# Retention layer of a decoder trunk: two half sums made earlier, another order in the first head, other output banks, and low parts one tile later

## The chip, the cores and the metric

The kernel runs on one core of a Trainium2 chip. The metric is the device time of one execution in microseconds (us). Engines are named as in the profile: PE is the matrix engine, DVE, ACT and POOL are the vector, scalar and GpSimd engines, SP issues the loads.

## What is computed

A trunk of two layers over 512 tokens of 1024 features, all in fp32. Layer 0 holds a retention between two SwiGLU feed-forward blocks, layer 1 a sparse attention between two more; the change concerns the retention alone and the blocks' ends next to it.

```python
def reference(x, ...):
    for layer in range(DEPTH):
        x = x + 0.5 * swiglu(rmsnorm(x, norm_ffn1[layer]), ...)
        h = rmsnorm(x, norm_mix[layer])
        x = x + retention(h, ...)        # layer 0; layer 1: dsa_attention
        x = x + 0.5 * swiglu(rmsnorm(x, norm_ffn2[layer]), ...)

def retention(h, w_in, w_out):           # 4 heads, dk 256, dv 512
    q, k, v, g = split(h @ w_in)
    q, k = rotate_pairs(q, cos, sin), rotate_pairs(k, cos, sin) * dk ** -0.5
    out = causal product of q, k, v with a decay per head
    out = out * rsqrt(mean(out * out) + eps)          # per head
    return (silu(g) * out) @ w_out
```

## The kernel before, in words

Everything stands in one function, `build`, with one block of code per engine; each is an order written out by hand, and the engines are tied by semaphores (`wait_ge`, `then_inc`). The loop `for s, kind in enumerate(SUBLAYERS)` runs over six stages: ffn, ret, ffn, ffn, dsa, ffn. The stream x lies in SBUF as eight tiles of 128 features by 512 tokens (`x_res`).

**Parts.** A product of fp32 operands is made of three matmuls, so every operand is split into a high part, which ACT copies with rounding (`part_hi`, `xn_hi`, `s_hi`), and a low part, which DVE makes as the operand minus its high part (`part_lo`, `xn_lo`, `s_lo`). There are four places for weight parts, used in turn: a part may be written once PE has used the one four before it (`ret_part_used`). `stream_hi` and `stream_lo` (L1041, L1546) make the parts of a tile of x for the next stage.

**Seven products in place of eight.** The products of values and gates, and those of a feed-forward block, are made in a Strassen-like scheme: x and the weights are cut in quarters, and PE makes the seven products x11w11, S1T1, S2T2, x12w21, S3T3, S4w22, x22T4 (`group_product`, L2577) of sums S of x quarters and sums T of weight quarters. DVE makes S1 to S4 (`make_s1` L1893, `make_s2`, `make_s4`, `make_s3`) in four 128x256 pieces each, S1 from a copy of x22 that ACT has scaled (`sum_part`, L1254); ACT and DVE split them (`sum_hi` L1257, `sum_lo` L1886, `s3_hi`, `s3_lo`). The sums T are added in place in the four weight quads (`add_quads`, L1951).

**A head.** PE projects q and k (`project`), makes x11w11, then the key scores (`key_scores`, L2601, which need q and k rotated by DVE, `rotate` L1938), then the other six products, then the head's results. For heads 1 and 2 it also makes the output product of the head before, between k and x11w11 (`head_out`, L2634): eight tiles d, each into the PSUM bank that `head_out_bank` (L622) names, which DVE adds to `x_res` (`update_head`, L2045). The banks repeat, so d waits for the update of d - 4, and x11w11 (banks 0, 1) waits for all eight (L2662).

**The end.** After head 3 PE makes the output product of head 2, then that of head 3 (eight tiles of 12 matmuls). DVE does `update` (L1566) and `stream_lo` for each tile, POOL squares each updated tile and adds it to `square_sum` (L888, L891) for the next norm. Then PE begins the next feed-forward block with its rest tiles, which need `part_lo` of `rest_raw` (L1530), split at d = 6 by ACT and at d = 7 by DVE.

## Time and profile before

| | us |
|---|---|
| median of 3 runs | 1993.64 (1992.08 to 1993.95) |
| the profiled execution | 1991.8 |
| its span, first to last instruction | 1990.0 |
| PE busy | 1954.5 (98%) |
| DVE busy | 1451.5 (73%) |
| ACT busy | 886.7 (45%) |
| POOL busy | 217.8 (11%) |
| retention stage, about | 361 to 755 |

The span lies inside the profiled execution's own time; the 1.8 us between them are before the first and after the last instruction. A timeline row gives the start, the duration, the engine and line, the operation, the count and, in brackets, how long the engine had sat idle before it and on whom. The ends of matmuls are modelled: on an unbroken stretch they start 0.227 us apart while each shows 0.39 us.

### The profile page before, as it was taken

How to read it: one execution, taken by the hardware profiler on the slowest of the kernel's cores; microseconds unless marked ns; L12 is line 12 of the kernel's file. 1: busy time of each engine (PE TensorE's matmuls, PEld its weight loads, DVE VectorE, ACT ScalarE, POOL GpSimd, SP SyncE). 2: the span in 40 equal slices, each digit the busy share in tenths (PEclk: the TensorE clock that was granted, in tenths of full speed). 3: DMA queues.
4: the chain of work that ended last, by engine and by line, in shares of the span. 5: the costliest groups of instructions: out<-in, count | busy, mean ns of one | idle time of the engine just before them, and what ended most of it. 6: DMA issues, size and time to landing. Idle time of an engine off the chain costs nothing.

```text
span 1990.0 us, 23578 instructions
## 1 busy us (share of the span) xinstructions
PE 1954.5 (98%) x9152; PEld 1611.6 (81%) x9152; DVE 1451.5 (73%) x1838; ACT 886.7 (45%) x1240; POOL 217.8 (11%) x163
## 2 busy tenths in 40 slices
PE   8999999999999999999999999999999999999998
PEld 7788888777777877888888888888897888888886
DVE  7999953776666858999944799984358769989732
ACT  5544632352424434555621545562158445555510
POOL 0000011100000013000011000002136340000021
PEclk9999999999999999999999999999999999999999
DMA  4234132331313130243132324223222014222221
GB/s 170 85 106 148 46 114 76 140 132 43 133 42 133 61 131 21 85 144 110 59 105 71 127 105 149 85 67 109 96 86 85 1 43 166 89 85 100 102 95 65
DMA packets 76189, 189.53 MB, mean 95 GB/s; under 512 B 4144, under 2 KB 12336, under 8 KB 73008
## 3 DMA queue, kind: packets, MB, share of 16 engines
q1 hardware_dynamic: 76080, 188.04, 27.1%
q8 instruction: 73, 1.20, 0.3%
q14 instruction: 36, 0.29, 0.0%
HBM read 185.92 MB, written 2.10 MB: 94 GB/s over the span
## 4 chain that ended last, share of the span: by engine, by line
PE 86%; DVE 9%; issue 2%; ACT 2%; SPq 0%; DMA 0%; POOL 0%; DVEq 0%; ACTq 0%
PE bank L2376 12%; PE bank L2378 12%; PE bank L2377 12%; PE bank L2368 11%; PE bank L2370 11%; PE bank L2369 11%; PE bank L2595 2%; PE bank L2596 2%; PE bank L2597 2%; PE bank L2621 2%; PE bank L2476 2%; DVE part_lo L1530 1%; PE bank L2849 1%; PE bank L2606 1%; PE bank L2794 1%
## 5 line engine op out<-in xcount | busy, mean ns | idle before, releaser
L1014 ACT ACTIVATE part_hi<-quad_w 128x1024 fp32r<-128x1024 f32 x280 | 293.3, 1064 | 278.0 <-PE bank L2378 195.1
L1530 DVE TENSOR_TENSOR part_lo<-quad_w,part_hi 128x1024 fp32r<-128x1024 f32 x280 | 329.9, 1217 | 25.3 <-ACT part_hi L1014 25.0
L2368 PE MATMUL bank<-gated_hi,out_hi 128*128 128x512 f32 x704 | 274.8, 390 | 0.0
L2370 PE MATMUL bank<-gated_hi,out_lo 128*128 128x512 f32 x704 | 274.0, 389 | 0.0
L2369 PE MATMUL bank<-gated_lo,out_hi 128*128 128x512 f32 x704 | 273.9, 389 | 0.0
L2376 PE MATMUL bank<-part_hi,s_hi 128*128 128x512 f32 x640 | 252.5, 394 | 3.0 <-DVE part_lo L1530 3.0
L2378 PE MATMUL bank<-part_hi,s_lo 128*128 128x512 f32 x640 | 249.4, 390 | 0.0
L2377 PE MATMUL bank<-part_lo,s_hi 128*128 128x512 f32 x640 | 249.1, 389 | 0.0
L2376 PE MATMUL bank<-part_hi,xn_hi 128*128 128x512 f32 x608 | 238.1, 392 | 8.0 <-DVE part_lo L1530 7.9
L2378 PE MATMUL bank<-part_hi,xn_lo 128*128 128x512 f32 x608 | 237.3, 390 | 0.0
L2377 PE MATMUL bank<-part_lo,xn_hi 128*128 128x512 f32 x608 | 237.3, 390 | 0.0
L1677 DVE TENSOR_TENSOR quad_w<-quad_w,quad_w 128x1024 f32<-128x1024 f32 x160 | 188.4, 1215 | 1.4 <-DMA quad_w<-w_ffn_in 0.4
L1568 DVE SCALAR_TENSOR_TENSOR x_res<-bank,x_res 128x512 f32<-128x512 f32 x40 | 27.5, 689 | 214.9 <-PE bank L2370 214.8
L1039 ACT ACTIVATE part_hi<-quad_w 128x1024 fp32r<-128x1024 f32 x84 | 87.6, 1059 | 156.4 <-PE bank L2370 103.9
L2370 PEld LDWEIGHTS bank<-gated_hi,out_lo 128*128 128x128 f32 x704 | 132.1, 188 | 27.7
L2369 PEld LDWEIGHTS bank<-gated_lo,out_hi 128*128 128x128 f32 x704 | 132.2, 188 | 27.2
L2368 PEld LDWEIGHTS bank<-gated_hi,out_hi 128*128 128x128 f32 x704 | 132.2, 188 | 27.0
L2376 PEld LDWEIGHTS bank<-part_hi,s_hi 128*128 128x128 f32 x640 | 120.2, 188 | 27.7 <-issue 4.0
L2376 PEld LDWEIGHTS bank<-part_hi,xn_hi 128*128 128x128 f32 x608 | 114.5, 188 | 33.5 <-DVE part_lo L1530 6.4
L2378 PEld LDWEIGHTS bank<-part_hi,s_lo 128*128 128x128 f32 x640 | 120.1, 188 | 25.3
L2377 PEld LDWEIGHTS bank<-part_lo,s_hi 128*128 128x128 f32 x640 | 120.3, 188 | 23.8
L1042 ACT ACTIVATE xn_hi<-x_res,gains 128x512 fp32r<-128x512 f32 x48 | 34.3, 722 | 232.3 <-DVE x_res L1568 217.9
(298 smaller groups left out, 3513.2 us busy)
## 6 DMA issues: line engine op xcount, KB each, us to landing
quad_w<-w_ffn_in SPq DMA_DIRECT2D x80, 1024.0 KB, 7.3
out_raw<-w_ffn_out SPq DMA_DIRECT2D x64, 704.0 KB, 4.1
quad_w<-w_ret_in SPq DMA_DIRECT2D x14, 1024.0 KB, 7.5
rest_raw<-w_ffn_in SPq DMA_DIRECT2D x32, 256.0 KB, 4.9
quad_w<-w_ret_in SPq DMA_DIRECT2D x16, 512.0 KB, 5.5
quad_w<-w_ret_out SPq DMA_DIRECT2D x8, 1024.0 KB, 5.6
w_raw<-w_dsa SPq DMA_DIRECT2D x7, 1024.0 KB, 4.8
x_res<-x_in SPq DMA_DIRECT2D x8, 256.0 KB, 6.5
```

The costliest lines, as they stand in the source:

```text
L1014: nc.scalar.activation(in_four(part_hi[part_slot(h)]), source, copy).then_inc(part_hi_made, 1)
L1039: nc.scalar.activation(ret_part_bufs(kind, h, i)[0], source, copy).then_inc(ret_hi_made, 1)
L1530: nc.vector.tensor_tensor(in_four(part_lo[part_slot(h)]), source, in_four(part_hi[part_slot(h)]).bitcast(FP32), ALU.subtract)\
L1677: nc.vector.tensor_tensor(quad_half(to, half), quad_half(to, half), quad_half(other, half), ALU.add).then_inc(sums_made, 1)
L2368: mm(to, w_hi_of[:, at:at + width], hi, start=start, stop=False)
L2369: mm(to, w_hi_of[:, at:at + width], lo, start=False, stop=False)
L2370: return mm(to, w_lo_of[:, at:at + width], hi, start=False, stop=stop)
L2376: mm(to, hi, in_four(part_hi[slot])[:, :, part], start=start, stop=False)
L2377: mm(to, hi, in_four(part_lo[slot])[:, :, part], start=False, stop=False)
L2378: return mm(to, lo, in_four(part_hi[slot])[:, :, part], start=False, stop=stop)
L2476: done = nc.tensor.transpose(tile(bank[6 + n], 2 * m + t), tile(from_[t], 2 * n + m), identity[:, :])
L2595: mm(bank[to + t][:, :], hi, w_hi_of, start=k == 0, stop=False)
```

## The change

1. **S1 and S2 earlier.** The scaled copies of x22 go to a place of their own (`ret_sum_part`), three of them ahead of the split of the first q weights on ACT, in the last turn of the feed-forward block, the fourth behind the last `stream_hi`. DVE makes three of the four pieces of S1 and of S2 right behind the split of the first q weights, before the update of the last tile; the fourth of each after the diagonal. S2 lies in `ret_s2`, the place that q rotated takes later, so S4 and the low part of S2 must come before the q rotation.
2. **The first head's order.** DVE splits both parts of x11w11 before the rotary tables are scaled, makes S4, the low part of S2 and the first sum T, and only then rotates q and k together; S3 comes behind the low parts of S2T2, and the low part of S4 late. ACT splits the first product before it copies the broadcast, and the high parts of S2T2 and x12w21 come ahead of those of S3.
3. **Banks.** For the output products of heads 0 and 1 `head_out_bank` gives 0, 1, 4, 5 in place of 4, 5, 0, 1; x11w11 then waits for six updates, and S1T1 (banks 4, 5) for all eight.
4. **The end.** `stream_lo` of a tile stands behind the update of the tile after it, and the split of the first rest part ahead of the update of tile 6, in place of tile 7.

```diff
+    ret_s2 = at("ret_s2", post + 8192, SUM)
+    ret_sum_part = at("ret_sum_part", post + 12288, SUM)
...
+        if h < RET_HEADS - 2:
+            return (0, 1, 4, 5)[d % 4]
         return ((4, 5, 2, 3) if h == RET_HEADS - 2 else (4, 5, 0, 1))[d % 4]
...
+        def scaled_copy(s, k):
+
+            nc.scalar.activation(cols(ret_sum_part, k, HALF_SEQ), cols(x_res, HALF_CHUNKS + k)[:, HALF_SEQ:],
+                                 copy, scale=gain(s, HALF_CHUNKS + k)).then_inc(x22_scaled, 1)
...
+                    if d == CHUNKS - 1 and not last and SUBLAYERS[s + 1] == "ret":
+                        for k in range(HALF_CHUNKS - 1):
+                            scaled_copy(s + 1, k)
...
+                    scaled_copy(s + 1, HALF_CHUNKS - 1)
...
-                for k in range(HALF_CHUNKS):
-                    nc.scalar.activation(cols(sum_part, k, HALF_SEQ), cols(x_res, HALF_CHUNKS + k)[:, HALF_SEQ:],
-                                         copy, scale=gain(s, HALF_CHUNKS + k)).then_inc(x22_scaled, 1)
-
...
-                        sum_hi(0, 4)
+                        sum_hi(0, 7)
+                        act.wait_ge(ret_lo_made, ret_part("k", 0, 1) + 1)
                         sum_hi(1, 8)
+                        product_hi(h, 0)
                         copy_broadcast(("norm", s), ret_r_norm)
-                        product_hi(h, 0)
                         sum_hi(3, 12)
                     elif h < RET_HEADS - 1:
...
+                    product_hi(h, 2)
                     if h == 0:
+                        product_hi(h, 3)
                         s3_hi()
-                    product_hi(h, 2)
                     copy_product(h, 1, p5, p5_copied)
-                    product_hi(h, 3)
+                    if h > 0:
+                        product_hi(h, 3)
                     product_hi(h, 4)
                     product_hi(h, 5)
...
+        def first_s1(s, k):
+
+            dve.wait_ge(x22_scaled, HALF_CHUNKS * sums_before(s) + k + 1)
+            nc.vector.scalar_tensor_tensor(
+                cols(s_raw[0], k, HALF_SEQ), cols(x_res, k)[:, HALF_SEQ:], gain(s, k),
+                cols(ret_sum_part, k, HALF_SEQ), ALU.mult, ALU.subtract).then_inc(s_made, 1)
+
+        def first_s2(s, k):
+
+            dve.wait_ge(s_made, 13 * sums_before(s) + (k + 1 if k < HALF_CHUNKS - 1 else 2 * k + 1))
+            nc.vector.scalar_tensor_tensor(
+                cols(ret_s2, k, HALF_SEQ), cols(x_res, k)[:, :HALF_SEQ],
+                minus_gains[:, bass.ds(s * CHUNKS + k, 1)],
+                cols(s_raw[0], k, HALF_SEQ), ALU.mult, ALU.add).then_inc(s_made, 1)
...
+                            dve.wait_ge(ret_lo_made, ret_part("q", 0, 1) + 1)
+                            for k in range(HALF_CHUNKS - 1):
+                                first_s1(s + 1, k)
+                            for k in range(HALF_CHUNKS - 1):
+                                first_s2(s + 1, k)
...
-                        dve.wait_ge(s_made, 13 * m + 4 + k + 1)
+                        dve.wait_ge(s_made, 13 * m + 8)
                         nc.vector.scalar_tensor_tensor(
                             cols(s_raw[3], k, HALF_SEQ), cols(x_res, HALF_CHUNKS + k)[:, :HALF_SEQ],
-                            gain(s, HALF_CHUNKS + k), cols(s_raw[1], k, HALF_SEQ), ALU.mult, ALU.add)\
+                            gain(s, HALF_CHUNKS + k), cols(ret_s2, k, HALF_SEQ), ALU.mult, ALU.add)\
                             .then_inc(s_made, 1)
...
-                make_s1()
-                make_s2()
+                first_s1(s, HALF_CHUNKS - 1)
+                first_s2(s, HALF_CHUNKS - 1)
                 sum_lo(0, 1)
+                split_ret("g", 0, 0)
+                split_ret("g", 0, 1)
                 dve.wait_ge(r_ready, broadcast_count(("norm", s)))
...
-                    rotate(h, "q")
                     if h == 0:
                         make_s4()
                         sum_lo(1, 2)
-                        first_sum(h, 0)
-                        first_sum(h, 1)
+                        both_halves(h, 0)
+                        dve.wait_ge(s_lo_made, 7 * m + 2)
+                    rotate(h, "q")
+                    if h == 0:
+                        pass
                     elif inner:
...
+                    product_lo(h, 2)
+                    if h == 0:
+                        make_s3()
+                    both_halves(h, 2)
+                    product_lo(h, 3)
+                    if h == 0:
+                        s3_lo()
+                    add_product(h, "S2T2", p1_copied, u2, u2_made, p1)
+                    product_lo(h, 4)
                     if h == 0:
                         sum_lo(3, 3)
-                        make_s3()
-                    product_lo(h, 2)
-                    both_halves(h, 2)
-                    if h == 0:
-                        s3_lo()
-                    product_lo(h, 3)
-                    add_product(h, "S2T2", p1_copied, u2, u2_made, p1)
-                    product_lo(h, 4)
                     make_v(h)
...
-                    if d == CHUNKS - 1:
+                    if d == CHUNKS - 2:
                         rest(s + 1, 0)
                     dve.wait_ge(ret_part_used, ret_part("o", h, d // 2) + d % 2)
                     if d % 2 == 0:
                         dve.wait_ge(head_half_done, CHUNKS // 2 * h + d // 2 + 1)
                     update(s, d, head_out_bank(h, d), 1.0)
-                    stream_lo(s + 1, d)
+                    if d > 0:
+                        stream_lo(s + 1, d - 1)
+                stream_lo(s + 1, CHUNKS - 1)
             else:
...
-                        pe.wait_ge(head_updated, CHUNKS * h)
+                        pe.wait_ge(head_updated, CHUNKS * h - 2)
...
+                    elif h < RET_HEADS - 1:
+                        pe.wait_ge(head_updated, CHUNKS * h)
```

Before, on DVE, at the start of the retention, behind the diagonal of the norm: S1, S2 and the low part of S1, and, behind the rotation of q, what stands before that of k (`s_raw_61` is S1, `s_raw_62` S2, `s_raw_64` S4, `s_hi` and `s_lo` their parts):

```order
L1898 SCALAR_TENSOR_TENSOR s_raw_61<-x_res,gains,sum_part 128x256 [waits x22_scaled,ret_lo_made]
L1898 SCALAR_TENSOR_TENSOR s_raw_61<-x_res,gains,sum_part 128x256 [waits x22_scaled] x3
L1907 SCALAR_TENSOR_TENSOR s_raw_62<-x_res,minus_gains,s_raw_61 128x256 [waits s_made,ret_lo_made]
L1907 SCALAR_TENSOR_TENSOR s_raw_62<-x_res,minus_gains,s_raw_61 128x256 [waits s_made] x3
L1890 TENSOR_TENSOR s_lo_65<-s_raw_61,s_hi_69 128x1024 [waits s_hi_made,s_made]
...
L1917 SCALAR_TENSOR_TENSOR s_raw_64<-x_res,gains,s_raw_62 128x256 [waits s_made,ret_part_used]
L1917 SCALAR_TENSOR_TENSOR s_raw_64<-x_res,gains,s_raw_62 128x256 [waits s_made] x3
L1890 TENSOR_TENSOR s_lo_66<-s_raw_62,s_hi_70 128x1024 [waits s_hi_made,s_made]
L1543 TENSOR_TENSOR part_lo_83<-quad_w_75,part_hi_79 128x1024 [waits ret_hi_made]
L1969 TENSOR_TENSOR quad_w_75<-quad_w_75,quad_w_76 128x4x256 [waits ret_lo_made,ret_quad1_loaded]
L1543 TENSOR_TENSOR part_lo_84<-quad_w_75,part_hi_80 128x1024 [waits ret_hi_made]
L1969 TENSOR_TENSOR quad_w_75<-quad_w_75,quad_w_76 128x4x256 [waits ret_lo_made,ret_quad1_loaded]
```

Now, the same stretch (`ret_s_169` is S2):

```order
L1599 SCALAR_TENSOR_TENSOR s_raw_61<-x_res,gains,ret_sum_part 128x256 [waits x22_scaled]
L1606 SCALAR_TENSOR_TENSOR ret_s_169<-x_res,minus_gains,s_raw_61 128x256 [waits s_made]
L1925 TENSOR_TENSOR s_lo_65<-s_raw_61,s_hi_69 128x1024 [waits s_hi_made,s_made]
L1557 TENSOR_TENSOR part_lo_83<-quad_w_75,part_hi_79 128x1024 [waits ret_hi_made]
L1557 TENSOR_TENSOR part_lo_84<-quad_w_75,part_hi_80 128x1024 [waits ret_hi_made]
L2077 TENSOR_TENSOR rot_cos<-rot_cos,ret_r_norm 128x512 [waits rotary_loaded,r_ready]
L2078 TENSOR_TENSOR rot_sin<-rot_sin,ret_r_norm 128x512
L1933 SCALAR_TENSOR_TENSOR s_raw_64<-x_res,gains,ret_s_169 128x256 [waits s_made,ret_part_used,vector_step]
L1933 SCALAR_TENSOR_TENSOR s_raw_64<-x_res,gains,ret_s_169 128x256 [waits s_made] x3
L1925 TENSOR_TENSOR s_lo_66<-ret_s_169,s_hi_70 128x1024 [waits s_hi_made,s_made]
L1985 TENSOR_TENSOR quad_w_75<-quad_w_75,quad_w_76 128x4x256 [waits ret_lo_made,ret_quad1_loaded] x2
L1960 TENSOR_TENSOR ret_temp<-bank,rot_cos 128x512 [waits ret_part_used,s_lo_made]
```

Six pieces of S1 and S2 are gone from here (three of each stand before the last update of x), and the q rotation (six instructions from the last row on) now stands directly before the k rotation.

Before, on DVE, the last tiles of the last head's output product (`part_lo_85<-rest_raw_100` is the low part that the next feed-forward block begins with):

```order
L1568 SCALAR_TENSOR_TENSOR x_res<-bank,x_res 128x512 [waits ret_part_used]
L1548 SCALAR_TENSOR_TENSOR xn_lo<-x_res,gains,xn_hi 128x512 [waits xn_hi_made]
L1568 SCALAR_TENSOR_TENSOR x_res<-bank,x_res 128x512 [waits head_half_done,ret_part_used]
L1548 SCALAR_TENSOR_TENSOR xn_lo<-x_res,gains,xn_hi 128x512 [waits xn_hi_made]
L1530 TENSOR_TENSOR part_lo_85<-rest_raw_100,part_hi_81 128x1024 [waits part_hi_made]
L1568 SCALAR_TENSOR_TENSOR x_res<-bank,x_res 128x512 [waits ret_part_used]
L1548 SCALAR_TENSOR_TENSOR xn_lo<-x_res,gains,xn_hi 128x512 [waits xn_hi_made]
L1530 TENSOR_TENSOR part_lo_86<-rest_raw_100,part_hi_82 128x1024 [waits part_hi_made]
```

Now:

```order
L1582 SCALAR_TENSOR_TENSOR x_res<-bank,x_res 128x512 [waits ret_part_used]
L1562 SCALAR_TENSOR_TENSOR xn_lo<-x_res,gains,xn_hi 128x512 [waits xn_hi_made]
L1544 TENSOR_TENSOR part_lo_85<-rest_raw_100,part_hi_81 128x1024 [waits part_hi_made]
L1582 SCALAR_TENSOR_TENSOR x_res<-bank,x_res 128x512 [waits head_half_done,ret_part_used]
L1562 SCALAR_TENSOR_TENSOR xn_lo<-x_res,gains,xn_hi 128x512 [waits xn_hi_made]
L1582 SCALAR_TENSOR_TENSOR x_res<-bank,x_res 128x512 [waits ret_part_used]
L1562 SCALAR_TENSOR_TENSOR xn_lo<-x_res,gains,xn_hi 128x512 [waits xn_hi_made] x2
L1544 TENSOR_TENSOR part_lo_86<-rest_raw_100,part_hi_82 128x1024 [waits part_hi_made]
```

The first rest part moved from behind the low part of tile 6 to ahead of the update of tile 6, and each low part of x stands behind the next tile's update.

On PE no instruction moves; two waits do. Now, head 1, the first S1T1 matmul, which waited for its weights' low parts alone:

```order
L2629 MATMUL bank<-q_rot,k_rot 128x256 x2
L2618 MATMUL bank<-part_hi_79,s_hi_69 128x512 [waits ret_lo_made,head_updated]
L2619 MATMUL bank<-part_lo_83,s_hi_69 128x512
L2620 MATMUL bank<-part_hi_79,s_lo_65 128x512
L2618 MATMUL bank<-part_hi_79,s_hi_69 128x512
```

The added wait is for all eight updates of the head before; x11w11 waits for the first six.

## Rows read from the trace of the kernel before

**Rows 1.** Busy time of each engine, section 1 of the page.
```profile
PE 1954.5 (98%) x9152; PEld 1611.6 (81%) x9152; DVE 1451.5 (73%) x1838; ACT 886.7 (45%) x1240; POOL 217.8 (11%) x163
```
**Rows 2.** Waits of PE, 340 to 800 us: total, times, longest.
```profile
PE bank L2376 <- DVE part_lo L1530: 3.4, 1, 3.4
PE bank L2595 <- DVE part_lo L1543: 2.8, 2, 2.4
PE bank L2595 <- DVE x_res L2050: 1.6, 2, 0.8
PE bank L2606 <- DVE k_rot L1947: 1.3, 1, 1.3
```
**Rows 3.** Timeline of PE: where it had been idle, and one row ahead of two.
```profile
389.90 0.39 PE L2597 MATMUL bank<-part_hi,xn_lo 128*128 128x512 f32 x1
391.54 0.70 PE L2606 MATMUL bank<-q_rot,k_rot 128*128 128x512 f32 x1 [1.25 <-DVE k_rot L1947]
...
403.98 0.47 PE L2595 MATMUL bank<-part_hi,s_hi 128*128 128x512 f32 x1 [2.39 <-DVE part_lo L1543]
...
410.11 0.47 PE L2595 MATMUL bank<-part_hi,xn_hi 128*128 128x512 f32 x1 [0.40 <-DVE part_lo L1543]
...
486.82 0.50 PE L2595 MATMUL bank<-part_hi,xn_hi 128*128 128x512 f32 x1 [0.79 <-DVE x_res L2050]
...
755.30 0.39 PE L2370 MATMUL bank<-last_ret_hi,part_lo 128*128 128x512 f32 x1
759.10 0.50 PE L2376 MATMUL bank<-part_hi,xn_hi 128*128 128x512 f32 x1 [3.41 <-DVE part_lo L1530]
```
**Rows 4.** Timeline of DVE, first head, to the rotation of k.
```profile
369.59 1.67 DVE L1898 SCALAR_TENSOR_TENSOR s_raw<-x_res,gains,sum_part 128x256 f32<-128x256 f32 x4
371.17 1.67 DVE L1907 SCALAR_TENSOR_TENSOR s_raw<-x_res,minus_gains,s_raw 128x256 f32<-128x256 f32 x4
372.88 1.23 DVE L1890 TENSOR_TENSOR s_lo<-s_raw,s_hi 128x1024 fp32r<-128x1024 f32 x1
374.60 0.69 DVE L2059 TENSOR_TENSOR rot_cos<-rot_cos,ret_r_norm 128x512 f32<-128x512 f32 x1 [0.49 <-ACT ret_r_norm L1047]
...
382.63 1.22 DVE L1543 TENSOR_TENSOR part_lo<-quad_w,part_hi 128x1024 fp32r<-128x1024 f32 x1
383.95 1.23 DVE L1969 TENSOR_TENSOR quad_w<-quad_w,quad_w 128x1024 f32<-128x1024 f32 x1
...
391.41 2.35 DVE L1543 TENSOR_TENSOR part_lo<-quad_w,part_hi 128x1024 fp32r<-128x1024 f32 x2
```
**Rows 5.** Timeline of DVE and ACT, first head, before S2T2.
```profile
398.67 1.22 DVE L1925 TENSOR_TENSOR s_raw<-x_res 128x1024 f32<-128x1024 f32 x1
402.61 2.36 DVE L1543 TENSOR_TENSOR part_lo<-quad_w,part_hi 128x1024 fp32r<-128x1024 f32 x2 [2.72 <-ACT part_hi L1039]
...
399.93 1.71 ACT L1266 ACTIVATE s_hi<-s_raw,gains 128x256 fp32r<-128x256 f32 x4 [8.51 <-DVE s_raw L1925]
401.54 1.99 ACT L1039 ACTIVATE part_hi<-quad_w 128x1024 fp32r<-128x1024 f32 x2
```
**Rows 6.** Timeline of DVE, ACT and POOL at the end of the last head.
```profile
752.26 1.04 ACT L1014 ACTIVATE part_hi<-rest_raw 128x1024 fp32r<-128x1024 f32 x1
...
755.30 1.54 DVE L1548 SCALAR_TENSOR_TENSOR xn_lo<-x_res,gains,xn_hi 128x512 fp32r<-128x512 f32 x1 [0.79 <-ACT xn_hi L1042]
756.77 2.28 DVE L1530 TENSOR_TENSOR part_lo<-rest_raw,part_hi 128x1024 fp32r<-128x1024 f32 x1
...
761.43 2.31 DVE L1530 TENSOR_TENSOR part_lo<-rest_raw,part_hi 128x1024 fp32r<-128x1024 f32 x1
...
756.37 1.59 POOL L891 TENSOR_TENSOR square_sum<-square_sum,ret_square 128x512 f32<-128x512 f32 x1
```
**Rows 7.** Busy time, first head from x11w11's end: us, PE, PEld, DVE, ACT, POOL, PEclk, DMA, GB/s.
```profile
390.00:441.00 51.00, 46.95 (x184) 33.88 (x183) 40.53 (x49) 25.05 (x37) 0.00 (x0) 1.00 0.35 129
```
**Rows 8.** The load of the second weight quad, issued at 363.36: KB, us to landing.
```profile
quad_w<-w_ret_in SPq DMA_DIRECT2D x1, 1024.0 KB, 9.0
```

More of the change, by code:

```diff
@@ L1252, in _ @@
             elif kind == "ret":
[L1253 to L1255 removed]
                 def sum_hi(n, made):
                     act.wait_ge(s_made, 13 * m + made)
[L1260 removed]
+                    raw = ret_s2 if n == 1 else s_raw[n]
+                    nc.scalar.activation(s_hi[n][:, :], raw[:, :], copy).then_inc(s_hi_made, 1)
                 def s3_hi():
@@ L1889, in sum_lo @@
                     dve.wait_ge(s_hi_made, 7 * m + made)
-                    nc.vector.tensor_tensor(s_lo[n][:, :], s_raw[n][:, :], s_hi[n][:, :].bitcast(FP32),
+                    raw = ret_s2 if n == 1 else s_raw[n]
+                    nc.vector.tensor_tensor(s_lo[n][:, :], raw[:, :], s_hi[n][:, :].bitcast(FP32),
                                             ALU.subtract).then_inc(s_lo_made, 1)
-                def make_s1():
-                    dve.wait_ge(ret_lo_made, ret_part("q", 0, 1) + 1)
-                    for k in range(HALF_CHUNKS):
-                        dve.wait_ge(x22_scaled, HALF_CHUNKS * m + k + 1)
-                        nc.vector.scalar_tensor_tensor(
-                            cols(s_raw[0], k, HALF_SEQ), cols(x_res, k)[:, HALF_SEQ:], gain(s, k),
-                            cols(sum_part, k, HALF_SEQ), ALU.mult, ALU.subtract).then_inc(s_made, 1)
-                def make_s2():
-                    dve.wait_ge(ret_lo_made, ret_part("k", 0, 1) + 1)
-                    for k in range(HALF_CHUNKS):
-                        dve.wait_ge(s_made, 13 * m + k + 1)
-                        nc.vector.scalar_tensor_tensor(
-                            cols(s_raw[1], k, HALF_SEQ), cols(x_res, k)[:, :HALF_SEQ],
-                            minus_gains[:, bass.ds(s * CHUNKS + k, 1)],
-                            cols(s_raw[0], k, HALF_SEQ), ALU.mult, ALU.add).then_inc(s_made, 1)
                 def make_s4():
@@ L2591, in group_product @@
                             if name == "S3T3" and h == 0:
-                                pe.wait_ge(s_lo_made, 7 * m + 3 + k + 1)
+                                pe.wait_ge(s_lo_made, 7 * m + 2 + k + 1)
                             for t in range(2):
```

1 line of the change is left out of this document (removed).

## The prediction

> **What bounds the kernel now.** I read the busy shares first: PE is busy for 1954.5 of 1990.0 us [rows 1]. The change leaves PE's instructions as they are, in number and order, so it can give back only time in which PE stands still between 361 and 760 us. The view of PE's waits lists these: 3.4 us once on the low part of a rest weight, 2.8 us in two waits on low parts of retention weights, 1.6 us in two waits on an update of x, 1.3 us on the rotated k [rows 2]. The timeline places them: 391.54, 403.98 and 410.11 in the first head, 486.82 in head 1 (its twin in head 2 is the second wait of that row), 759.10 at the next block's start [rows 3]. The idle parts are 1.25 + 2.39 + 0.40 + 2 x 0.79 + 3.41 = 9.03 us. A stall costs a little more than its idle part: 391.54 - 389.90 is 1.64, where unbroken matmuls start 0.23 apart, so 1.41 for 1.25 of idle; 759.10 - 755.30 is 3.80, so 3.57 for 3.41 [rows 3]. With 0.16 more for each of six stalls the whole is **10.0 us**. No gain can be larger, unless the change reaches somewhere I don't see.
>
> **First head: the rotated k.** PE has x11w11 done at 390.13 (389.90 + 0.23) and gets k at 391.54 [rows 3]. On DVE three of four pieces of S1 leave this stretch, 3/4 of 371.17 - 369.59 = 1.2 us, and three of four of S2, with the wait behind them 1.2 us more (of 372.88 - 371.17 = 1.71) [rows 4]. The two sums T stood alternating with splits that they waited for, 1.32 us from one start to the next (383.95 - 382.63) where 1.14 is the pace; now they stand together, which saves 0.3. The wait of 0.49 us for the broadcast norm [rows 4] disappears behind two splits that need no norm. Against that DVE now waits for ACT twice: for S1's high part, which can start when S1 ends at 370.1 and takes about 1.0, half of the 1.99 for two [rows 5] (0.6 us lost), and for the first weight part, which ACT makes third, at 373.1, when DVE is free at 372.4 (0.7 us lost). Net 1.2 + 1.2 + 0.3 + 0.5 - 1.3 = 1.9: k is rotated at 389.6, 0.5 us before PE wants it. The stall of **1.4 us** goes. The margin is as thin as my error; a miss of 0.5 would leave a few tenths. Both rotations now stand directly behind each other; nothing waits for q alone, since the key scores need both.
>
> **First head: S2T2.** What held PE here was a detour. DVE made S3 at 398.67, ACT took 1.71 us for its four high parts from 399.93, and only then, at 401.54, the high parts of S2T2, for which DVE had waited 2.72 us [rows 5]. The change turns both orders round. DVE spends 398.67 - 391.41 = 7.26 us from the split of S1T1 to S3 [rows 4, 5], of which the low part of S4 (1.14) leaves; so the split of S2T2 starts at 389.6 + 6.1 = 395.7 and its first half is there at 396.9. ACT can make the high part once the sum is there, near 393. PE wants it at 403.98 - 2.55 (this stall) - 1.41 (the one before) = 400.0. Gone: 2.39 + 0.16 = **2.55 us**, with 3 us to spare.
>
> **First head: x12w21.** Behind that DVE has two splits, S3 and two sums, some 5.7 us, so this split starts at 401.4 and its first half ends at 402.6; PE wants it at 400.0 + 24 x 0.227 = 405.5. Gone: 0.40 + 0.16 = **0.56 us**. What is late next: the same count, with 1.14 for each split or sum and 0.60 for each 512-wide addition, brings the first low part of S4w22 at 415.0 for a PE that wants it at 416.3, and x22T4 at 420.9 for 421.8. These are the closest places; DVE as a whole has slack, 40.53 us busy in 51 [rows 7]. The weight sums need the second quad, on chip at 363.36 + 9.0 = 372.4 [rows 8], ten microseconds ahead of its use. The later loads of the head are released by these sums and splits, so they start earlier too.
>
> **What is added before the stage.** Three scaled copies on ACT and six small DVE instructions (about 1.2 + 1.2 us by rows 4) come ahead of the last update of the block before. They stand where DVE and ACT wait for PE's last output tile and for the q weights; their cover is the rest of a tile's time, some 6 us. I cost them at nothing; uncovered, they would be 2.4 us on the last update, which PE needs only for the eighth feature tile of q.
>
> **Heads 1 and 2.** PE waited for the eighth update before x11w11. Now it waits for the sixth, whose product was finished two tiles (2 x 12 x 0.227 = 5.4 us) before; the other two updates have all of x11w11 and the key scores, over 9 us. Both stalls go: 2 x (0.79 + 0.16) = **1.9 us**. Bank 0 as the first output bank is no new wait: the turned results in it are read by then, since PE waits for their low parts anyway.
>
> **The end.** DVE ran behind PE here: each tile cost it an update, 0.79 us of waiting for ACT's high part and a low part of up to 1.54 us [rows 6], 2.92 in all against PE's 12 x 0.227 = 2.72. The rest part came last, ending at 756.77 + 2.28 = 759.05, and PE started at 759.10 [rows 3, 6]. With the low part one tile later the 0.79 disappears, so DVE keeps PE's pace and updates tile 5 once PE has it, at 755.53 - 2 x 2.72 = 750.1 and a little. ACT's rest part is then ready at 752.7 (it takes 1.04 [rows 6]), and DVE's at 753.9, or 755.0 if it takes 2.28. PE wants it at 755.53: no stall. But the second rest part is now due at 755.53 + 5.44 = 760.97, and it stands behind two updates and three low parts. Its wait: from 752.7 one split, two updates (0.6 each), three low parts and a split. With splits of 1.14 and low parts of 1.0 that is ready at 759.4 (tile 7 comes no sooner), with 2.3 and 1.47 at 762.9. I take low parts of 1.3 and splits of 1.5 and 1.9, between the two, since POOL will be busy for most of that time: 761.2, a stall of 0.2, with its restart **0.4 us**. So 3.57 - 0.4 = **3.2 us** here, between 1.5 and 3.6.
>
> What lengthens these rows is POOL. The split at 756.77 took 2.28 us where others take 1.22 [rows 4, 6]; POOL's addition ran from 756.37 to 757.96, and the split ended 1.09 us after that. The Trainium skill, page "SBUF — State Buffer", section "Who interferes with whom", has the rule: a DVE instruction with two SBUF inputs contends with a GpSimd instruction that reads SBUF, and whoever issues first keeps the shared port for its whole instruction. By that rule it speaks against the new place of the rest part, in the midst of POOL's squares, and the sum would take the high end of every row above, a gain of 8.1 in place of 9.6.
>
> **Sum.** 1.4 + 2.55 + 0.56 + 1.9 + 3.2 = **9.6 us**. The profiled execution took 1991.8 us (span 1990.0), so it would be 1982.2 (span 1980.4). The median shown is 1993.64, 1.8 above the profiled one; less 9.6 it is **1984.0 us**. About 0.2% (4 us) is what a measurement of this kernel can tell from no change.
>
> **Rivals.**
> 1. *The stall at the end moves to the second rest part.* Every DVE row there takes its long form, 762.9 against 760.97, so 1.9 us come back: gain 8.1, **1985.5 us**. For it: the low part shown took 1.54 and both rest splits 2.3 [rows 6]. Against: all seven in their long form at once is the extreme.
> 2. *The wait in the first head moves along.* k arrives late, or S4w22 or x22T4, whose margins are 1.3 and 0.9 us, becomes the new stall because DVE now carries S3 and S4's low parts later. With 1 to 1.5 us at each of two such places: gain about 7, **1986.6 us**. For it: margins under 1.5 us. Against: rows 7.
> 3. *Slower.* q rotated lies in S2's place, so both rotations now wait for S4, for S2's low part and the sums T. Should one of these be late, k is late by all of it, and PE with it, from 0.5 us on, us for us. Rows 8 give 10 us between the landing of the second quad and its use; to come out over 0.2% slower the sums would have to be 0.5 + 9.6 + 4 = 14 us late, the load 33 us long in place of 9.0. **Over 1997.6 us**.
> 4. *The change doesn't do what it says*: PE is held at these places by something that the profile puts down to DVE, and the stalls stay, though an edit or two bites. Gain under 4, **about 1991 us**. Against it: at 759.10 PE starts 0.05 us after the end of DVE's row, 759.05 [rows 3, 6].
>
> **Chances.** Forecast (gain 9.0 to 10.3) 0.62; rival 1 0.20; rival 2 0.12; rival 4 0.04; rival 3 0.02. The first three are all faster by over 0.2%: 0.94; within: 0.04; slower: 0.02. The range: below, the lowest run shown, 1992.1, less 10.3, is 1981.8; above, rival 2 with a little of the runs' spread, 1987.2. That leaves out rival 4, rival 3 and the worst of rival 2, and some scatter of the median.
>
> **What would show it.** Right: PE's waits between 340 and 800 us shrink from 9 us to under 1; the key scores start at 390.1 and S2T2 near 400.0; x11w11 of head 1 follows head 0's output product without a gap; the rest product starts 2.7 us after the last tile of the output product and at most a short wait stands before its second part. PE ends the last head's output product 6.4 us earlier (1.4 + 2.55 + 0.56 + 1.9), near 749.1. Wrong: a PE wait of over 1 us on `k_rot`, on S4w22's or x22T4's low part, or on the rest part; a later last update at 361; or stalls gone and a span that doesn't follow.

## The result, and the profile after

The changed kernel takes **1981.01 us**, median of four runs (1980.59 to 1981.29); the kernel before takes 1992.86 beside it (1991.87 to 1993.95). The ratio is 0.9938 with a 95% interval of 0.9926 to 0.9949, so 11.9 us or 0.6% less. The forecast was 1984.0 us in a range from 1981.8: the direction came out, and every stall that the forecast named went away, but the measured time lies 3.0 us below the forecast and 0.8 below the range.

In the profiled executions the span went from 1990.0 to 1979.5 us, 10.5 less. PE's waits between 340 and 800 us, the view of [rows 2], have no entry left. Busy time per engine (section 1 of the page of the changed kernel) has hardly moved against [rows 1]:

```profile
PE 1952.8 (99%) x9152; PEld 1611.3 (81%) x9152; DVE 1446.8 (73%) x1838; ACT 887.1 (45%) x1240; POOL 219.3 (11%) x163
```

PE's timeline at the places of [rows 3]: no row is longer than its neighbours and none has an idle time before it.

```profile
389.86 0.39 PE L2620 MATMUL bank<-part_hi,xn_lo 128*128 128x512 f32 x1
390.09 1.45 PE L2629 MATMUL bank<-q_rot,k_rot 128*128 128x512 f32 x3
...
399.90 0.39 PE L2618 MATMUL bank<-part_hi,s_hi 128*128 128x512 f32 x1
...
405.34 0.39 PE L2618 MATMUL bank<-part_hi,xn_hi 128*128 128x512 f32 x1
...
481.02 0.39 PE L2618 MATMUL bank<-part_hi,xn_hi 128*128 128x512 f32 x1
...
748.20 0.39 PE L2393 MATMUL bank<-last_ret_hi,part_lo 128*128 128x512 f32 x1
748.42 0.39 PE L2399 MATMUL bank<-part_hi,xn_hi 128*128 128x512 f32 x1
```

Subtracting these starts from those of [rows 3] gives the gain as it builds up: 391.54 - 390.09 = 1.45; 403.98 - 399.90 = 4.08; 410.11 - 405.34 = 4.77; 486.82 - 481.02 = 5.80; 759.10 - 748.42 = 10.68. It is 7.10 from the key scores of head 2 to the last head's output product. The two traces stand 0.04 apart at 361, ahead of all this.

DVE in the first head, the same timeline as in [rows 4, 5]:

```profile
371.23 1.22 DVE L1925 TENSOR_TENSOR s_lo<-s_raw,s_hi 128x1024 fp32r<-128x1024 f32 x1 [0.68 <-ACT s_hi L1271]
373.06 2.36 DVE L1557 TENSOR_TENSOR part_lo<-quad_w,part_hi 128x1024 fp32r<-128x1024 f32 x2 [0.60 <-ACT part_hi L1044]
...
388.86 0.69 DVE L1963 TENSOR_TENSOR k_rot<-ret_temp 128x512 f32<-128x512 f32 x1
...
395.61 2.35 DVE L1557 TENSOR_TENSOR part_lo<-quad_w,part_hi 128x1024 fp32r<-128x1024 f32 x2
397.88 1.22 DVE L1941 TENSOR_TENSOR s_raw<-x_res 128x1024 f32<-128x1024 f32 x1
...
401.28 2.35 DVE L1557 TENSOR_TENSOR part_lo<-quad_w,part_hi 128x1024 fp32r<-128x1024 f32 x2
...
413.62 2.35 DVE L1557 TENSOR_TENSOR part_lo<-quad_w,part_hi 128x1024 fp32r<-128x1024 f32 x2
```

k is rotated at 389.55, 0.54 ahead of PE; both new waits for ACT are there, 0.68 and 0.60; the low parts of S2T2 come ahead of S3, with no wait for ACT where [rows 5] had 2.72.

The end of the last head, DVE, ACT and then POOL, to be read beside [rows 6]:

```profile
743.79 1.15 DVE L1562 SCALAR_TENSOR_TENSOR xn_lo<-x_res,gains,xn_hi 128x512 fp32r<-128x512 f32 x1
745.62 1.30 DVE L1544 TENSOR_TENSOR part_lo<-rest_raw,part_hi 128x1024 fp32r<-128x1024 f32 x1 [0.68 <-ACT part_hi L1019]
...
749.23 2.54 DVE L1562 SCALAR_TENSOR_TENSOR xn_lo<-x_res,gains,xn_hi 128x512 fp32r<-128x512 f32 x2
751.69 2.06 DVE L1544 TENSOR_TENSOR part_lo<-rest_raw,part_hi 128x1024 fp32r<-128x1024 f32 x1
...
744.54 1.04 ACT L1019 ACTIVATE part_hi<-rest_raw 128x1024 fp32r<-128x1024 f32 x1
...
745.92 2.16 POOL L896 TENSOR_TENSOR square_sum<-square_sum,ret_square 128x512 f32<-128x512 f32 x1
...
751.40 1.27 POOL L893 TENSOR_TENSOR ret_square<-x_res 128x512 f32 x1 [0.18 <-POOL square_sum L896]
```

The 0.79 us of waiting for ACT ahead of each low part is gone. The first rest part is ready at 746.92, 1.5 us ahead of PE; the second at 753.75, and PE needs it at 748.42 + 5.44 = 753.86. It is the tightest place of this block now, and it holds by 0.1 us.

### The profile page after: what moved, and what is told of

The parts are those of the page before. It is cut to its first block, busy times and chain, and to the rows that moved or that the text cites. A ratio compares the mean times of both kernels' runs of the same rounds, so it can differ in the third digit from the quotient of the medians.

```text
span 1979.5 us, 23580 instructions
## 1 busy us (share of the span) xinstructions
PE 1952.8 (99%) x9152; PEld 1611.3 (81%) x9152; DVE 1446.8 (73%) x1838; ACT 887.1 (45%) x1240; POOL 219.3 (11%) x163
## 4 chain that ended last, share of the span: by engine, by line
PE 88%; DVE 7%; issue 2%; ACT 2%; SPq 0%; DMA 0%; POOL 0%; DVEq 0%; ACTq 0%
PE bank L2399 12%; PE bank L2401 12%; PE bank L2400 12%; PE bank L2391 12%; PE bank L2393 12%; PE bank L2392 12%; PE bank L2620 3%; PE bank L2618 3%; PE bank L2619 3%; PE bank L2644 2%; PE bank L2499 2%; DVE part_lo L1544 1%; PE bank L2629 1%; PE bank L2874 1%; PE bank L2819 1%
## 5 line engine op out<-in xcount | busy, mean ns | idle before, releaser
L1538 DVE TENSOR_TENSOR out_lo<-out_raw,out_hi 128x1408 fp32r<-128x1408 f32 x64 | 123.2, 1944 | 20.5 <-ACT out_hi L1011 20.4
```

Source lines behind the costliest of these rows:

```text
L1538: nc.vector.tensor_tensor(lo[:, :size], raw[:, :size], hi[:, :size].bitcast(FP32), ALU.subtract)\
```

## The experiments

The theory at this point: the time is PE's unbroken stream plus its stalls, each worth its own idle time and restart. The rival was that the parts share something or absorb one another. A second question was open from the start: 3.0 us of error, of which only 0.9 lies between the two profiled executions. The other 2.1 is how the medians stand to them: before 1.84 above the profiled execution, after 0.28 below it. Offsets below are starts of PE's rows against the changed kernel's trace, less the offset at 361 us, where the runs already differ by up to 0.9 us, in two by 1.3 and 1.8, through what happened in the first block. They come from one execution each; the medians come from all executions of a run.

**The end of the stage undone.** DVE's loop is again as before:

```
-                    if d == CHUNKS - 2:
+                    if d == CHUNKS - 1:
                         rest(s + 1, 0)
...
-                    if d > 0:
-                        stream_lo(s + 1, d - 1)
-                stream_lo(s + 1, CHUNKS - 1)
+                    stream_lo(s + 1, d)
```

> The change with its part at the end of the stage undone: each low part of the stream stands behind its own update again, and the rest part ahead of the last update. Theory (each stall is worth its own idle time and restart, whatever is done elsewhere): PE's start of the rest product comes 3.6 to 3.7 us late again, and the time is 1981.0 + 3.7 = 1984.7 us. Rival (with 7 us of other stalls gone DVE meets the end in another order and loses less, or the stall is partly made up behind it): 2 us or less, 1983 us. On the spread: if the 1.8 us by which two runs of the kernel before lie above its other two belong to this end, the runs of this kernel fall on two levels, near 1984.7 and 1986.5; if they belong to another stall, they lie within 0.7 us as those of the change do.

Measured: 1986.16 us (1985.18 to 1987.24, five runs), ratio to the kernel before 0.9961 [0.9947, 0.9975]. PE starts the rest product 3.59 us late, as expected. But the median is 5.15 above the changed kernel's. The trace says why. PE's timeline behind the stall:

```profile
748.01 0.39 PE L2391 MATMUL bank<-last_ret_hi,part_lo 128*128 128x512 f32 x1
751.82 0.79 PE L2397 MATMUL bank<-part_hi,xn_hi 128*128 128x512 f32 x1 [3.42 <-DVE part_lo L1544]
752.41 0.63 PE L2398 MATMUL bank<-part_lo,xn_hi 128*128 128x512 f32 x1
752.83 0.63 PE L2399 MATMUL bank<-part_hi,xn_lo 128*128 128x512 f32 x1
...
757.10 0.63 PE L2397 MATMUL bank<-part_hi,xn_hi 128*128 128x512 f32 x1
...
758.66 0.40 PE L2399 MATMUL bank<-part_hi,xn_lo 128*128 128x512 f32 x1
758.90 0.39 PE L2397 MATMUL bank<-part_hi,xn_hi 128*128 128x512 f32 x1
```

Matmuls start 0.427 us apart where the pace is 0.227, and the busy time by stretch of the same run (PE, PEld, DVE, ACT, POOL, then the granted clock, DMA share, GB/s) shows the clock at its lower level, 1.2 in place of 2.4 GHz:

```profile
748.00:752.00 4.00, 0.58 (x3) 0.19 (x2) 3.96 (x3) 0.00 (x1) 2.60 (x2) 0.89 0.00 0
752.00:758.00 6.00, 6.00 (x15) 4.65 (x16) 5.21 (x8) 5.16 (x8) 2.65 (x2) 0.50 0.00 0
```

By the sum over features, 11 us on, another 2.97 us are lost. The profiled execution of the kernel before went through the same stall at full clock; its stretch behind it:

```profile
759.00:765.00 6.00, 5.90 (x26) 4.90 (x27) 5.21 (x8) 5.17 (x8) 2.66 (x2) 1.00 0.00 0
```

Its offset grows by 0.08 us there, where the run above loses 2.97. So this price falls in some executions and not in others. It is no part of any row of before, and it would explain why that kernel's median lies above its profiled execution. The five runs don't fall on the two levels that were named as possible, 1984.7 and 1986.5; they lie between 1985.2 and 1987.2.

**Output banks and waits on x undone.** `head_out_bank` and PE's waits of heads 1 and 2 as before.

> The change with the output banks of heads 0 and 1 and the waits on the updates of x as they were. Theory: two stalls of 1.12 us each come back ahead of x11w11 of heads 1 and 2, 1981.0 + 2.2 = 1983.2 us. Rival (the six-update wait costs little because DVE, being earlier now, makes the eighth update earlier too): under 1 us, below 1982.0 us. On the spread: runs near 1983.2 and 1985.0 if the two levels of the kernel before belong to these waits, else all within 0.7 us.

Measured: 1982.81 us (1982.25 to 1983.78, four runs), 0.9945 [0.9928, 0.9962]. The two stalls are back with 0.8 us of idle each, and PE is 2.24 us later behind them. Each is worth 1.12 by the trace (the median moves by 1.8 us in all): besides the 0.95 forecast the matmuls behind it are slower, for x11w11 takes 5.62 us in the kernel before (486.82 to the key scores at 492.44) and 5.44 in the change. The four runs scatter by 1.5 us, with no stall in this block over 0.8 us.

**The first head undone.** The kernel before with only the parts at the banks and at the end.

> The kernel before with the parts of the change at the output banks and at the end, the first head as it was. Theory: the stalls ahead of the key scores, S2T2 and x12w21 are all back, 1.5 + 3.3 = 4.8 us, 1985.9 us; and nothing else moves, so that this run's distance from the change and those of the two runs above add up to the whole of 11.8 us less what only the median of the kernel before has (10.7 by the two profiled executions). Rival (the parts share something): the sum of the three distances is off the 10.7 us by more than 1 us. On the spread: two levels 1.8 us apart if they belong to the first head.

Measured: 1985.96 us (1985.71 to 1987.52, five runs), 0.9962 [0.9948, 0.9976]. PE starts the rest product 4.85 us later. By the traces the three parts add up: 3.59 + 2.24 + 4.85 = 10.7, as measured at once. By the medians they come to 5.15 + 1.80 + 4.95 = 11.9, which is 1.2 more than 10.7, past the 1 us at which the rival was to count. The surplus is in the first term, the run in whose trace the clock fell, and not in PE's waits. So no sharing shows in the stalls; the medians hold something besides them.

**S3's detour put back.** In the change, ACT makes S3's high parts ahead of those of S2T2 again, and DVE makes S3 ahead of S2T2's low parts:

```
+                    if h == 0:
+                        s3_hi()
                     product_hi(h, 2)
-                    if h == 0:
-                        product_hi(h, 3)
-                        s3_hi()
...
-                    product_lo(h, 2)
                     if h == 0:
                         make_s3()
+                    product_lo(h, 2)
```

> The change with only the order around S3 put back: DVE makes S3 ahead of the low parts of S2T2, and ACT makes S3's high parts ahead of S2T2's high parts; the low part of S4 stays later. Theory: PE starts S2T2 5.3 us behind DVE's start of S3, as before; S3 now starts near 395.6, so PE has S2T2 at 400.9 where it wants it near 400.0, a stall of 0.9 to 1.2 us, 1982.1 us, and x12w21 follows without a stall. Rival (the detour was the whole of the 2.5 us, the other moves nothing): 2.5 us, 1983.5 us. Rival (starting 3 us earlier is enough, the order does not matter): no stall, 1981.0 us.

Measured: 1983.02 us (1982.79 to 1985.21, four runs), 0.9949 [0.9932, 0.9965]. DVE, then PE:

```profile
395.91 1.21 DVE L1939 TENSOR_TENSOR s_raw<-x_res 128x1024 f32<-128x1024 f32 x1
399.85 2.36 DVE L1555 TENSOR_TENSOR part_lo<-quad_w,part_hi 128x1024 fp32r<-128x1024 f32 x2 [2.73 <-ACT part_hi L1044]
...
401.23 0.47 PE L2616 MATMUL bank<-part_hi,s_hi 128*128 128x512 f32 x1 [0.86 <-DVE part_lo L1555]
...
417.69 0.47 PE L2616 MATMUL bank<-part_hi,s_hi 128*128 128x512 f32 x1
...
423.56 0.47 PE L2616 MATMUL bank<-part_hi,xn_hi 128*128 128x512 f32 x1
```

The wait of 2.72 is back (2.73), and PE starts 5.32 us behind S3. PE starts S2T2 1.03 us later than in the change, where the kernel before is 2.5 later on account of this stall. So the stall had two halves: 1.5 us went because DVE comes to S3 earlier, 1.0 because it no longer goes round by S3. The rows of 0.47 at 417.69 and 423.56 are short restarts at the two places that the prediction had called next, S4w22 and x22T4; together they cost 0.57, so the rival that the wait moves along was real: it comes when DVE does S3 and its wait for ACT first. One of the four runs is 2.1 us above the next at a mean clock of 0.995; where in it the clock fell is not known, since only one execution is profiled.

**Only the low parts back behind their updates**, the rest part left where the change has it.

> The change with each low part of the stream behind its own update again, the rest part left two updates before the end. Theory (both halves of this part of the change are needed): DVE is late at the end as before, by the 0.79 us of waiting for ACT in each tile; the first rest part is ready near 748.5 for a PE that wants it at 748.4, but the second stands behind two updates, two waits and two low parts, near 756.3 for 753.9: a stall of 2 to 2.8 us and 1981.0 + 2.7 = 1983.7 us, more in executions in which the clock falls. Rival (the rest part's place is the whole of it): under 0.5 us, below 1981.5 us. Rival (the low part's place is the whole of it): 3.4 us or more, over 1984.4 us.

Measured: 1983.66 us (1982.87 to 1983.94, four runs), 0.9947 [0.9932, 0.9962]. PE's rows with an idle time:

```profile
749.10 0.50 PE L2397 MATMUL bank<-part_hi,xn_hi 128*128 128x512 f32 x1 [0.52 <-DVE part_lo L1544]
756.70 0.50 PE L2397 MATMUL bank<-part_hi,xn_hi 128*128 128x512 f32 x1 [1.87 <-DVE part_lo L1544]
```

This is rival 1 of the prediction, made: the stall moves to the second rest part. PE loses 2.93 us in the two places. Moving the rest part alone gains 0.7 of 3.6 us; with the low part one tile later it gains all of it.

**PE kept busy through the stall**, on the kernel with its end undone:

```
                     head_out(h, d)
+                pe.wait_ge(xn_lo_made, CHUNKS * (s + 1) + 1)
+                for i in range(14):
+                    mm(bank[6][:, :], tile(xn_hi, 0), cols(xn_hi, 0), start=True, stop=True)
```

> As the run with the end of the stage undone, with 14 matmuls of 128x512 added on PE behind the last tile of the last head's output product, into a bank that nobody reads: PE works through most of the 3.4 us in which it stood still, 14 x 0.227 = 3.2, and starts the rest product when it did. Theory (the clock falls because PE stood still): the slow stretch never comes, all runs lie within 0.7 us at 1981.0 + 3.7 = 1984.7 us, 1.5 below the 1986.2 of the run without the added matmuls. Rival (the clock is another matter and the 1.5 us are a price of this order of work): 1986.2 us, with the same spread of 2 us. Added matmuls cost PE nothing by either.

Measured: **1984.36 us**, five runs from 1984.26 to 1984.44, 0.9952 [0.9938, 0.9965]. PE still starts the rest product late, 3.63 us counted as above:

```profile
748.03 3.33 PE L2719 MATMUL bank<-xn_hi 128*128 128x512 f32 x14
751.66 0.50 PE L2397 MATMUL bank<-part_hi,xn_hi 128*128 128x512 f32 x1 [0.29 <-DVE part_lo L1544]
```

and the busy time by stretch has the clock up:

```profile
752.00:758.00 6.00, 6.00 (x28) 4.92 (x27) 5.21 (x8) 5.24 (x9) 2.67 (x2) 1.00 0.00 0
```

Work that nobody reads takes 1.8 us off the median and shrinks the spread from 2.1 to 0.2 us: 28 matmuls fall into the stretch where there were 15. The idle time is the cause of the lower clock, and at this place its price in the median is 1.8 us. The Trainium skill, page "TensorE: Matmul & The Clock Gate", section "HAM oscillation — how this bites in real kernels", has the mechanism: a wait for data in which PE idles lets the clock gate fall, and the next matmuls start at half rate. The trace agrees: the granted clock is 0.50 behind the stall and 1.00 without it. The section "What's actually happening" of the same page of the Trainium skill says of a kernel's start that the number of slow matmuls differs from run to run of one kernel. Behind this stall it was 14 in one profiled execution and none in that of the kernel before.

**The kernel before again, for its spread.**

> The kernel before once more, for its spread: nine of its runs now lie between 1991.9 and 1995.4 us, and the mean granted clock of PE goes with the time (0.997 at the lowest, 0.994 at the highest). Theory (a stall of PE is followed, in some executions, by matmuls at the lower clock; after the 3.4 us stall of the run with its end undone 14 matmuls ran 0.427 us apart where 0.227 is the pace, 2.8 us lost): again runs from 1991.9 to about 1995, in steps near 2 to 3 us or their parts, each with its clock; and where the profiled run is one above 1993, the lost time lies in a stretch of slow matmuls right behind one of PE's stalls of over 2 us. Rival (the clock falls at places that have nothing to do with these stalls): the slow stretch lies elsewhere, in stages that the change does not touch, and the change has as many of them.

Measured: 1994.33 us (1991.66 to 1996.15, eleven runs), ratio 1.0003 [0.9994, 1.0012]. The mean granted clock falls, by and large, as the time rises: 0.997 at 1991.66, 0.996 at 1993.06, 0.995 at 1994.20, 0.994 at 1996.15. The profiled run happened to be the lowest. Its trace has slow stretches near 10 and 1536 us alone and none behind the stalls of this block, so the place could be tested only by taking the idle time away.

**PE kept busy in the kernel before**: 14 matmuls at the end as above, and 10 into bank 2 ahead of S2T2 in the first head. All stalls stay.

> The kernel before with PE kept busy through its two longest stalls in this block: 10 added matmuls of 128x512 ahead of S2T2 in the first head (2.3 us of the 2.4) and 14 behind the last head's output product (3.2 us of the 3.4), into banks that nobody reads. No stall is taken away. Theory (what lies between the lowest run of the kernel before, 1991.7, and its median, 1993.8, is lower clock behind these two stalls): 1991.7 to 1992.0 us in nearly all runs, the spread of 4.5 us down to 1 us or so. Rival (the lower clock comes behind shorter stalls too, or elsewhere in the program): the median goes down by less than 1 us and runs above 1994 remain.

Measured: **1991.54 us** (1990.56 to 1992.33, eleven runs), 0.9987 [0.9978, 0.9996], where the kernel before had 1994.05 (1991.54 to 1995.41, fifteen runs). PE's rows of the added work and behind it:

```profile
401.08 2.43 PE L2673 MATMUL bank<-xn_hi 128*128 128x512 f32 x10
403.64 0.47 PE L2595 MATMUL bank<-part_hi,s_hi 128*128 128x512 f32 x1
...
758.77 0.50 PE L2376 MATMUL bank<-part_hi,xn_hi 128*128 128x512 f32 x1 [0.28 <-DVE part_lo L1530]
```

So 2.5 us of the kernel before were lower clock behind its two longest stalls, and no run above 1993 is left. The spread shrinks from 3.9 to 1.8 us, not to 1: some of it has another source, which stays open. One candidate is the first block, where the slow stretches lie at different places from trace to trace; the highest and the lowest of PE's offsets at 361 us are 3.1 us apart. Added to 10.7 us of stalls this makes 13.2, against 12.8 between the medians of the last comparison (1994.05 and 1981.28).

**The change again.**

> The change once more, for its spread. Theory: with the stalls of over 2 us in this block gone, its runs lie within 1 us of each other, near 1981.0, the granted clock of all of them 0.996 or 0.997. Rival: more runs show the scatter of the kernel before, up to 1984.

Measured: 1981.28 us (1980.18 to 1981.54, five runs), 0.9936 [0.9923, 0.9950]. Four runs lie within 0.4 us; the fifth is 1.0 below them, at a mean clock of 0.998.

**A stall made elsewhere**: six multiplications on DVE ahead of the rotation of q in the first head.

```
+                    if h == 0:
+                        for n in range(6):
+                            link(nc.vector.tensor_tensor(cols(ret_temp, 0), rot_cos[:, :], rot_sin[:, :], ALU.mult))
```

> The change with six more multiplications of 128x512 on DVE, each behind the one before, ahead of the rotation of q in the first head, some 0.7 us each, 4.3 us in all. Theory: DVE had k rotated 0.5 us ahead of PE's need, so PE stands still for 3.8 us ahead of the key scores, and again for up to 0.5 us at a part behind it; with the clock as it was 1981.0 + 4.1 = 1985.1 us, and up to 3 us more in the executions in which the clock falls behind this stall, so runs between 1985 and 1988. Rival (the clock falls only behind the stall at the block's end, where matmuls of another kind follow): no spread, 1985.1 us. Rival (DVE's slack takes it up): under 2 us.

Measured: 1986.73 us (1985.71 to 1988.22, five runs), 0.9965 [0.9952, 0.9978]. DVE and PE by the timeline, then the busy time of the stretch behind the stall:

```profile
380.50 4.31 DVE L2092 TENSOR_TENSOR ret_temp<-rot_cos,rot_sin 128x512 f32<-128x512 f32 x6
...
392.68 6.28 PE L2632 MATMUL bank<-q_rot,k_rot 128*128 128x512 f32 x16 [3.71 <-DVE k_rot L1963]
398.61 0.59 PE L2621 MATMUL bank<-part_hi,s_hi 128*128 128x512 f32 x1
```

```profile
392.70:398.70 6.00, 6.00 (x17) 3.33 (x17) 5.63 (x7) 2.12 (x2) 0.00 (x0) 0.72 0.01 3
```

DVE's slack took none of it up beyond the margin: PE idles 3.71 us. The key scores then take 398.61 - 392.68 = 5.93 us where the change has 4.13 (S1T1 starts at 394.22 there). That is another 1.80 us, 0.11 of which the kernel before pays there at full clock too. The rest is the clock, at another place and with matmuls of another kind. The price does not belong to the block's end.

**PE kept busy in the change, outside this block.** Its own profile has two slow stretches, behind stalls of 2.25 us (first block) and 2.18 us (attention). Nine matmuls were added in each.

> The change with PE kept busy through two stalls outside this block, behind which its profile shows matmuls at the lower clock: 9 added matmuls of 128x512 ahead of the first block's S1T1 (2.25 us idle before 41.05, granted clock 0.59 and 0.84 in the two 3 us behind it) and 9 ahead of the attention block's first turned probabilities (2.18 us idle before 1523.04, then 0.65 and 0.78). Theory: each place gives back (0.41 + 0.16) x 3 = 1.7 us and (0.35 + 0.22) x 3 = 1.7 us in the executions in which the clock fell, so 1977.6 to 1981 us, and 1977.6 us if it falls there every time. Rival (the added matmuls delay what PE does next, or the clock falls later instead): 1981.0 us or more.

Measured: 1981.37 us (1980.51 to 1982.10, five runs), 0.9939 [0.9925, 0.9952]: nothing gained. The first block, in the change and then with the added matmuls:

```profile
42.00:48.00 6.00, 6.00 (x21) 4.74 (x21) 5.96 (x9) 3.06 (x4) 0.00 (x0) 0.72 0.00 0
```

```profile
42.00:48.00 6.00, 6.00 (x33) 5.03 (x32) 5.95 (x7) 3.10 (x4) 0.00 (x0) 1.00 0.00 1
```

The clock did stay up, but DVE is busy for nearly all of these 6 us: PE runs faster there and waits for DVE a little later. That wait is longer than in the change, 2.36 for 0.77 us, and the clock falls behind it instead (0.74 over the 6 us from 54.5), as the rival had it:

```profile
54.56 0.77 PE L2399 MATMUL bank<-part_hi,xn_hi 128*128 128x512 f32 x1 [2.36 <-DVE part_lo L1544]
```

In attention the nine matmuls began only at 1521.09, since PE waited for ACT first, and ended after the stall would have. The clock then stayed at 1.00, and PE still waited for DVE's `dsa_temp` (0.41 and 0.21 us). So at both places a higher clock gained nothing, because PE did not set the pace behind it. None of the kernels here is faster than the change.

**POOL taken away beside the low parts**, on the kernel with its end undone: `square` and `square_sum` of the following norm cut to 16 columns, so that this kernel leaves out most of that norm's sum of squares.

> As the run with the end of the stage undone, with POOL's squares and sums of squares for the norm behind the retention cut from 512 to 16 columns (the following feed-forward block's norm is left wrong by it), so that POOL is nearly idle while DVE makes low parts. Theory (DVE's low parts of 1.5 us and its rest part of 2.3 us are long because POOL reads SBUF beside them, 0.75 and 1.2 are their own times): DVE needs 0.6 + 0.79 + 0.75 = 2.1 us for a tile, less than PE's 2.7, the rest part ends near 749.0 in place of 751.8, the stall shrinks from 3.4 to 0.8 us or less, and the time is 1982 us in place of 1986.2. Rival (they are long for a reason of their own, the update before them or ACT beside them): rows and time as in that run.

Measured: 1982.26 us (1980.90 to 1983.21, four runs), 0.9940 [0.9925, 0.9955]. DVE, then PE:

```profile
749.30 0.75 DVE L1564 SCALAR_TENSOR_TENSOR xn_lo<-x_res,gains,xn_hi 128x512 fp32r<-128x512 f32 x1 [0.79 <-ACT xn_hi L1049]
749.97 1.22 DVE L1546 TENSOR_TENSOR part_lo<-rest_raw,part_hi 128x1024 fp32r<-128x1024 f32 x1
...
751.24 0.50 PE L2399 MATMUL bank<-part_hi,xn_hi 128*128 128x512 f32 x1 [0.82 <-DVE part_lo L1546]
```

Beside POOL the low part took 1.54 and the rest part 2.28 us [rows 6]; alone they take 0.75 and 1.22, and the stall shrinks from 3.4 to 0.8 us. POOL's squares made three quarters of the stall at the end. The rule of the Trainium skill that the prediction weighed (page "SBUF — State Buffer", section "Who interferes with whom") holds here, and in the change it works both ways: at 745.62 DVE issued first and kept its 1.30 us, while POOL's addition at 745.92 took 2.16; at 751.69 POOL's square had been running since 751.40, and DVE's part took 2.06, 1.08 us beyond POOL's end. The gain of 8.1 us that the prediction gave by this rule took every row at its long form; in the change the first rest part was issued ahead of POOL, and that extreme did not come.

## Why the prediction missed, step by step

**The step that failed** is in its sum: "The median shown is 1993.64, 1.8 above the profiled one; less 9.6 it is 1984.0 us." It carried the 1.8 us over to the changed kernel as a constant. By the runs with added matmuls they were lower clock behind PE's stalls, in those executions in which the clock fell, and went away with the stalls: 2.5 us less when PE was only kept busy, and a changed kernel whose median lies 0.3 below its profiled execution. This is 2.1 of the 3.0 us. The profiled execution of before was at full clock behind this block's stalls, so its rows could not show the price, but the three times shown, two near 1993.8 and one at 1992.1, could have raised the question. "No gain can be larger" (10.0 us) failed for two reasons. The profiled executions alone, in which the clock did not fall behind these stalls, are 10.5 us apart, because restarts were priced too low; the clock's part comes on top. Both put the time below the range: its lower end took 10.3 us off the lowest run shown.

**The terms of the sum** were 1.1 us short by 770 us. The profiled execution of the change loses some 0.25 of that near 1620, where its repetition and the kernel before don't, so 0.9 is left between the profiled executions. Key scores: forecast 1.41, measured 1.52 with the slower key scores behind. S2T2 and x12w21: 3.11 forecast, 3.30 measured between 395 and 412. Heads 1 and 2: 2 x 0.95, measured 2 x 1.12. The end: 3.2 forecast, 3.66 measured at 770. So restarts cost more than their first late matmul, 0.1 to 0.2 us each, 0.6 in all by the first five, and the 0.4 us that the second rest part was to give back did not come.

**Point by point.** The rotated k at 389.6, and 0.5 of margin: measured 389.55 and 0.54. ACT's new waits 0.6 and 0.7: 0.68 and 0.60, the other way round. S2T2 at 400.0: 399.90. Its low parts at 395.7: 395.61. The low parts of x12w21, forecast from 401.4, start at 401.28; those of S4w22, whose first half was to be ready at 415.0, at 413.62, so at 414.8; no stall. The output product of the last head 6.4 us earlier: 7.1, by the terms above. The second rest part was forecast 0.2 us late and is 0.1 early, because the first rest part took 1.30 in place of 1.5 (DVE issued ahead of POOL) and the three low parts 3.7 together in place of 3.9, while the second rest part took 2.06 in place of 1.9.

**The rivals.** Rival 1 and rival 2 did not occur but both exist one edit away, as the runs on the low parts and on S3 showed. Rival 3's price, from 0.5 us on us for us, was too low: 4.3 us added on DVE cost 3.7 of idle and 1.8 behind it, nearly all of it clock. Rival 4 is refuted; each stall ended where DVE's row was moved.

## What to carry to other kernels

Before a stall of PE is priced, look at the granted clock behind it, and at the spread of the runs: here, where PE set the pace and idled for 3.4 or 3.7 us, executions were seen that paid another 1.8 to 3 us, which a profile of a good execution does not show, and the offset between median and profiled time went with the stalls. If such a stall can't be removed, matmuls that nobody reads through the wait recover the clock's part (1.8 and 2.5 us here), but only where PE sets the pace behind it. When a helper row is long, ask which engine reads SBUF beside it before moving it.

## What was not expected of the hardware

A stall of 3.4 us was followed by 14 matmuls 0.427 us apart, 2.97 us lost, and made the runs of one kernel scatter by 2.1 us; filled with matmuls, they scatter by 0.2. The fall comes in some executions and not in others. In the first block, with the same instructions, the kernel before waited 2.32 us ahead of 55.52 and ran on at a clock of 1.00, while the change's repetition waited 2.35 us ahead of 55.26 and had 0.72 over the 6 us behind it. And behind a stall of 0.8 us, with the clock at 1.00, x11w11 takes 0.18 us longer than without, its first row 0.50 for 0.39 [rows 3]; what that is stays open.
